# Gate one-hots laid out as pairs of tokens, and modulation blocks multiplied as four column strips with four buffers

## The diff under test

The modulation stage takes four weight buffers instead of two and multiplies each block as four strips of 128 columns, strip `j` into output partitions 32j to 32j + 31; the stationary operand is padded with zeros from 2 to 32 columns. The copy out of PSUM takes 128 partitions x 128 columns, and 24 matmuls against selected columns of the identity turn the rows into columns. In the gates phase the one-hot tensors are laid out as [8 pairs of tokens, 128 keys, 2] instead of [128 keys, 16 tokens], and the matmuls read them accordingly.

```diff
@@ -233,60 +233,70 @@
     nc, d = k.nc, k.dram
     N = DEPTH * 6 * KT // 4
     TILES = DEPTH * 6 * KT
+    NB, STRIP = 4, 32
+    assert N % NB == 0 and STRIP * 4 == P
     with ExitStack() as ctx:
         sb, sem = k.stage(ctx, "mod")
-        cond, silu = sb("cond", [P, KT, 2]), sb("silu", [P, KT, 2])
+        cond, silu = sb("cond", [P, KT, 2]), sb("silu", [P, KT, STRIP])
         bias = sb("bias", [P, TILES, 2])
-        w = sb("w", [P, 2, KT, 4 * P])
-        rows = sb("rows", [2, TILES * P])
+        w = sb("w", [P, NB, KT, 4 * P])
+        rows = sb("rows", [P, N, P])
         out = k.mod[:].rearrange("p l s k g -> p (l s k) g")
-        small, activated = sem("small_loaded"), sem("silu_ready")
-        w_loaded = [sem(f"w{b}_loaded") for b in range(2)]
-        made, taken, turned = [sem(f"row{b}_ready") for b in range(2)], sem("rows_taken"), sem("turned")
+        small, cleared, activated = sem("small_loaded"), sem("silu_cleared"), sem("silu_ready")
+        w_loaded = [sem(f"w{b}_loaded") for b in range(NB)]
+        made, taken = [sem(f"row{b}_ready") for b in range(NB)], [sem(f"row{b}_taken") for b in range(NB)]
+        turned = sem("turned")
         block = ctx.enter_context(nc.Block())
 
         @block.sync
         def _(sp):
             sp.dma_start(cond[:], d["cond"]).then_inc(small, 16)
             sp.dma_start(bias[:], d["b_mod"]).then_inc(small, 16)
-            for b in range(2):
+            for b in range(NB):
                 sp.sem_inc(made[b], 1)
-            with sp.Fori(0, N // 2) as i:
-                for b in range(2):
+            with sp.Fori(0, N // NB) as i:
+                for b in range(NB):
                     sp.wait_ge(made[b], i + 1)
-                    sp.dma_start(w[:, b], d["w_mod"][bass.ds(2 * i + b, 1)].rearrange("o p k n -> p (o k) n")
+                    sp.dma_start(w[:, b], d["w_mod"][bass.ds(NB * i + b, 1)].rearrange("o p k n -> p (o k) n")
                                  ).then_inc(w_loaded[b], 16)
 
         @block.scalar
         def _(act):
             act.wait_ge(small, 32)
-            nc.scalar.activation(silu[:], cond[:], ACT.Silu).then_inc(activated, 1)
+            act.wait_ge(cleared, 1)
+            nc.scalar.activation(silu[:, :, 0:2], cond[:], ACT.Silu).then_inc(activated, 1)
 
         @block.tensor
         def _(pe):
             pe.wait_ge(activated, 1)
-            with pe.Fori(0, N // 2) as i:
-                for b in range(2):
+            with pe.Fori(0, N // NB) as i:
+                for b in range(NB):
                     pe.wait_ge(w_loaded[b], 16 * (i + 1))
-                    pe.wait_ge(taken, 2 * i + b + 1)
+                    pe.wait_ge(taken[b], i + 1)
                     for kt in range(KT):
-                        last = nc.tensor.matmul(k.ps[0:2, b, 0:4 * P], silu[:, kt, :], w[:, b, kt],
-                                                start=(kt == 0), stop=(kt == KT - 1))
+                        for j in range(4):
+                            last = nc.tensor.matmul(k.ps[j * STRIP:(j + 1) * STRIP, b, 0:P], silu[:, kt],
+                                                    w[:, b, kt, j * P:(j + 1) * P],
+                                                    start=(kt == 0), stop=(kt == KT - 1))
                     last.then_inc(made[b], 1)
-            pe.wait_ge(taken, N + 2)
-            for t in range(TILES):
-                last = nc.tensor.transpose(k.ps[:, 2, 2 * t:2 * t + 2], rows[:, t * P:(t + 1) * P],
-                                           k.c("ident")[0:2, 0:2])
+            for b in range(NB):
+                pe.wait_ge(taken[b], N // NB + 1)
+            pick = k.c("ident").rearrange("p (j m) -> p j m", m=STRIP)[:, :, 0:2]
+            for n in range(N):
+                last = nc.tensor.matmul(k.ps[:, 2, 8 * n:8 * (n + 1)].rearrange("p (j g) -> p j g", g=2), rows[:, n],
+                                        pick, start=True, stop=True)
             last.then_inc(turned, 1)
 
         @block.vector
         def _(dve):
-            dve.sem_inc(taken, 2)
-            with dve.Fori(0, N // 2) as i:
-                for b in range(2):
+            nc.vector.memset(silu[:], 0.0).then_inc(cleared, 1)
+            for b in range(NB):
+                dve.sem_inc(taken[b], 1)
+            with dve.Fori(0, N // NB) as i:
+                for b in range(NB):
                     dve.wait_ge(made[b], i + 2)
-                    nc.vector.tensor_copy(rows[:, bass.ds((2 * i + b) * 4 * P, 4 * P)], k.ps[0:2, b, 0:4 * P]
-                                          ).then_inc(taken, 1)
+                    nc.vector.tensor_copy(rows[:, bass.ds(NB * i + b, 1)].rearrange("p o n -> p (o n)"),
+                                          k.ps[:, b, 0:P]).then_inc(taken[b], 1)
             dve.wait_ge(small, 32)
             dve.wait_ge(turned, 1)
             nc.vector.tensor_tensor(out, k.ps[:, 2, 0:2 * TILES].rearrange("p (q g) -> p q g", g=2), bias[:], ALU.add)
@@ -1700,9 +1710,9 @@
         turned = sb("turned", [P, 3, ND])
         scaled = sb("scaled", [P, ND])
         pick = sb("pick", [P, 4, ND], F16)
-        iota = sb("iota", [P, NK, G], F16)
-        hot = sb("hot", [P, NK, G], F16)
-        second, high, low = (sb(n, [P, 2, NK, G], F16) for n in ("second", "high", "low"))
+        iota = sb("iota", [P, G // 2, NK, 2], F16)
+        hot = sb("hot", [P, G // 2, NK, 2], F16)
+        second, high, low = (sb(n, [P, 2, G // 2, NK, 2], F16) for n in ("second", "high", "low"))
         stage = sb("stage", [P, 2, NK, HALF])
         turn_made, turn_taken = sem("turn_ready"), sem("turn_taken")
         hot_ready = [sem(f"one_hot{j}_ready") for j in range(2)]
@@ -1743,9 +1753,9 @@
                                 pe.wait_ge(ps_free[j], 2 * n + q + 1)
                                 for u in range(q * TG, (q + 1) * TG):
                                     o = ps[:, 2 * j + q, (u % TG) * NK:(u % TG + 1) * NK]
-                                    nc.tensor.matmul(o, second[:, j, :, u], high[:, j, :, u], start=True, stop=False)
-                                    last = nc.tensor.matmul(o, second[:, j, :, u], low[:, j, :, u],
-                                                            start=False, stop=True)
+                                    s = second[:, j, u // 2, :, u % 2]
+                                    nc.tensor.matmul(o, s, high[:, j, u // 2, :, u % 2], start=True, stop=False)
+                                    last = nc.tensor.matmul(o, s, low[:, j, u // 2, :, u % 2], start=False, stop=True)
                                 last.then_inc(used[j], 1)
 
         @block.scalar
@@ -1769,7 +1779,8 @@
 
         @block.vector
         def _(dve):
-            nc.vector.tensor_copy(iota[:], bcast(k.c("iota"), 2, [P, NK, G]))
+            for e in range(2):
+                nc.vector.tensor_copy(iota[:, :, :, e], bcast(k.c("iota"), 1, [P, G // 2, NK]))
             for c in range(NDC):
                 dve.wait_ge(turn_made, c + 1)
                 nc.vector.tensor_copy(turned[:, :, c * P:(c + 1) * P],
@@ -1791,7 +1802,8 @@
                         n = (2 * c + b) * PER + g
                         for j in range(2):
                             now = pick[:, :, bass.ds(2 * G * n + G * j, G)]
-                            kind = [bcast(now[:, m], 1, [P, NK, G]) for m in range(4)]
+                            kind = [bcast(now[:, m].rearrange("p (t e) -> p t e", e=2), 2, [P, G // 2, NK, 2])
+                                    for m in range(4)]
                             nc.vector.tensor_tensor(hot[:], iota[:], kind[0], ALU.is_equal)
                             dve.wait_ge(used[j], 2 * n + 2)
                             nc.vector.tensor_tensor(second[:, j], iota[:], kind[1], ALU.is_equal)
```

## What the kernel has to compute

```python
# modulation, for the latent tokens (c) and the context tokens (c_ctx), layer i
mod_p = jnp.split((jax.nn.silu(c_ctx) @ w_mod[i] + b_mod[i])[None, None, :], 6, axis=-1)
mod_s = jnp.split((jax.nn.silu(c) @ w_mod[i] + b_mod[i])[:, None, :], 6, axis=-1)
...
# PEER: every token picks 16 experts in each of 8 heads, i1 and i2 being the two halves of an expert's number
eid = (i1 * N_KEYS + i2).reshape(t, PEER_HEADS * PEER_TOPK)
gate = jax.nn.softmax(cv, axis=-1).reshape(t, PEER_HEADS * PEER_TOPK)
u = jnp.take(u_tab, eid, axis=0)
act = jax.nn.gelu(jnp.einsum('td,ted->te', xb, u).astype(jnp.float32), approximate=False) * gate
vv = jnp.take(v_tab, eid, axis=0)
return jnp.einsum('te,ted->td', act.astype(xb.dtype), vv)
```

## The kernel as it stood

| | before |
|---|---|
| time, median of 3 (lowest to highest) | 6183.04 us (6181.94 to 6185.15) |
| profiled execution: its own time, span | 6180.4 us, 6178.6 us |
| mean granted TensorE clock | 0.871 |
| busy over the span: PE, DVE, ACT, POOL | 81%, 69%, 27%, 14% |
| modulation matmuls: first start, last row copied, first squares of the next stage | 31.65, 214.85, 223.95 us |
| gates phase of layer 0: first matmul, last store issued | 1636.24, 1822.84 us |
| gates phase of layer 1: start of its last matmul | 5030.1 us |
| VectorE, one one-hot operation (L1795, L1797, L1799, L1800) | 1225, 1225, 1225, 1218 ns |
| ScalarE, one read-out of eight tokens (L1764) | 2024 ns |
| 4 MB of gates, issue to landing | 11.1 us |
| 2 MB of modulation weights, issue to landing | 7.8 us |

### Profiler output for the unedited kernel

How to read it: one execution, slowest core, us unless ns; L and a number is a source line. 1 busy time by engine, 2 the same in 40 slices (tenths; PEclk the granted TensorE clock), 3 DMA queues, 4 the chain that set the end, 5 groups by cost and what they waited for, 6 DMA issues and landing times. The chain is left out here.

```text
span 6178.6 us, 78766 instructions
## 1 busy us (share of the span) xinstructions
PE 5017.7 (81%) x27154; PEld 4336.7 (70%) x27154; DVE 4258.4 (69%) x8059; ACT 1682.5 (27%) x2272; POOL 872.4 (14%) x548
## 2 busy tenths in 40 slices
PE   7677767676689999999677777777766679999998
PEld 1266766566458898998566667776765459999997
DVE  0255555439748999999455566555459649999998
ACT  0022222312243333333211122222112343333333
POOL 0000000001003333333000000000001003333432
PEclk9788888888559999999788898898987559999999
DMA  7211101101049999999000000000101159999996
GB/s 266 101 42 35 35 14 38 41 29 46 27 178 380 385 401 397 405 405 355 30 25 21 16 18 25 22 23 25 57 24 37 59 220 401 407 404 400 403 401 256
DMA packets 287008, 1058.65 MB, mean 171 GB/s; under 512 B 24176, under 2 KB 130928, under 8 KB 214256
## 3 DMA queue, kind: packets, MB, share of 16 engines
q0 software_dynamic: 73728, 536.90, 21.5%
q1 hardware_dynamic: 176240, 385.02, 17.2%
q10 hardware_dynamic: 36864, 134.23, 5.6%
HBM read 998.92 MB, written 57.15 MB: 171 GB/s over the span
## 5 line engine op out<-in xcount | busy, mean ns | idle before, releaser
L1911 POOL DMA_INDIRECT dense_ring<-in_peer_uv,rows x512 | 787.1, 1537 | 1921.2 <-DVE dense_total L2041 1209.7
L1925 PE MATMUL psum<-peer_in_hi,dense_u_hi 128*128 128x384 f32 x2048 | 691.8, 338 | 68.6 <-DVE dense_u_lo L2023 68.6
L1925 PE MATMUL psum<-peer_in_hi,dense_u_lo 128*128 128x384 f32 x2048 | 691.4, 338 | 0.0
L1925 PE MATMUL psum<-peer_in_lo,dense_u_hi 128*128 128x384 f32 x2048 | 690.0, 337 | 0.0
L2041 DVE SCALAR_TENSOR_TENSOR dense_total<-dense_ring,dense_scaled,dense_total 128x1024 f32<-128x1024 f32 x508 | 629.0, 1279 | 0.1
L2028 DVE SCALAR_TENSOR_TENSOR dense_ring<-dense_ring,tokens 128x1024 f32<-128x1024 f32 x512 | 623.4, 1218 | 0.0
L1936 PE MATMUL psum<-dense_v_hi,dense_a_lo 128*128 128x512 f32 x1536 | 602.6, 392 | 0.0
L1936 PE MATMUL psum<-dense_v_lo,dense_a_hi 128*128 128x512 f32 x1536 | 602.1, 392 | 0.0
L1936 PE MATMUL psum<-dense_v_hi,dense_a_hi 128*128 128x512 f32 x1536 | 597.8, 389 | 3.7 <-DVE dense_a_lo L2057 3.7
L1617 POOL TENSOR_TENSOR top_w_lo<-top_w,top_w_hi 128x1024 fp32r<-128x1024 f32 x32 | 85.2, 2679 | 3316.9 <-ACTq L1584 3316.8
L1925 PEld LDWEIGHTS psum<-peer_in_hi,dense_u_hi 128*128 128x128 f32 x2048 | 388.0, 189 | 80.4 <-DVE dense_u_lo L2023 70.6
(11 more groups left out here) (357 smaller groups left out, 10092.3 us busy)
## 6 DMA issues: line engine op xcount, KB each, us to landing
dense_u<-in_peer_u SPq DMA_DIRECT2D x256, 512.0 KB, 8.5
dense_v<-in_peer_uv ACTq DMA_DIRECT2D x256, 512.0 KB, 8.9
mod_w<-in_w_mod SPq DMA_DIRECT2D x24, 2048.0 KB, 7.8
gate_matrix<-gate_stage SPq DMA_DIRECT2D x12, 4096.0 KB, 11.1
dense_g<-gate_matrix SPq DMA_DIRECT2D x128, 384.0 KB, 12.0
gdn_w<-in_gdn_w_in SPq DMA_DIRECT2D x48, 512.0 KB, 3.3
ssd_w<-in_ssd_w_in SPq DMA_DIRECT2D x40, 512.0 KB, 3.3
top_w<-in_peer_w_q SPq DMA_DIRECT2D x32, 512.0 KB, 3.9
```

The costliest lines, as they stand in the source:

```text
L1911: nc.gpsimd.indirect_dma_start(out=ring[:, s % RING], out_offset=None, in_=uv_dram, in_offset=bass.IndirectOffsetOnAxis(ap=rows[:, s // NG ...
L1925: last = nc.tensor.matmul(out, w[:, b, cut], parts[x][:, kt], start=(kt == 0 and m == 0), stop=(kt == KT - 1 and m == 2))
```

## A guess before measuring

The prediction took the modulation stage to become bound by weight loads and the gates phase by VectorE: 6183 less 50 less 120 gives near 6013 us; it expected 6015 us, within 5990 to 6070.

## Timing with the edit

Faster: a run takes 2.6% less time than it did.

| | before | after |
|---|---|---|
| time, median (lowest to highest) | 6182.49 us (6170.1 to 6185.15, 4 runs) | 6020.21 us (6008.21 to 6037.57, 4 runs) |
| ratio, 95% interval | | 0.9744 (0.9716 to 0.9771) |
| profiled execution: its own time, span | 6180.4, 6178.6 us | 6037.57, 6035.8 us |
| first squares of the stage after the modulation | 223.9 us | 158.4 us |
| gates phase of layer 0: first one-hot to first load of the experts phase | 1631.2 to 1834.9: 203.7 us | 1569.5 to 1716.0: 146.5 us |

The change saves 162 us of the median. The profiled execution after the change is the longest of its four, so its stages are read each for itself, not by the difference of the two spans.

A forecast was written before the change was run, and what follows sets the result against it.

The forecast's parts named there:

- its 50: Modulation stage: ends near 164 instead of 215 us, about 50 us saved.
- their 120: Gates phases: 24 steps in each of two layers save 2.5 us each, about 120 us.
- the slow matmuls: Gates phase: 1.87 ns a column against 0.83 contiguous, put down to operand elements 32 bytes apart; 4 as pairs.
- a step of 5.1 us: Gates phase: VectorE's four operations and two drains set the step, about 5.1 us instead of 7.65.
- ScalarE's two read-outs: Gates phase: about 4.5 us a step, staying below VectorE's time.
- The rival: Gates phases: VectorE's operations take 2.4 us each on pairs, a step 10 us, kernel near 6246 us; slower given 0.05.
- The four strips: Modulation stage: strips run side by side, so a block's multiply falls far below its load's time.
- The load pace: Modulation stage: estimated 370 GB/s, between 348 and 398, so 2.1 MB take 5.7 us.
- strips that run one after another: Modulation stage: the matrix engine still binds, only some 15 us saved, kernel at 6048 us; no separate chance given.

## Review

### Why the prediction was right

The kernel went from 6182 to 6020 us, where 6015 was forecast within 5990 to 6070. The main cause of the gain is the gates phase: the operands of its matmuls, among them the one that TensorE streams through the array, lay with 32 bytes between their elements, and each matmul of 128 columns took 0.239 us; with pairs of tokens side by side (4 bytes) it takes 0.106 us at the same granted clock of 0.50, and VectorE, not TensorE, sets the pace. That part alone gave 115 us (ratio 0.9808, 0.9786 to 0.9829). The second cause is the modulation stage, which alone gave 60 us (0.9906, 0.9881 to 0.993). The mechanisms were forecast rightly; that the total came within 5 us is partly luck. The modulation gave 10 us or more beyond its 50, the gates some 5 less than their 120, and the two together 13 less than each part alone adds up to.

Point by point:

- The forecast put the slow matmuls down to the distance of the operands' elements, since contiguous operands ran at 0.83 ns a column at the same clock and these at 1.87. This held, and the runs say more: with 16 bytes between elements, in all operands, the matmuls took 0.23 us and the kernel 6134 us; with 32 bytes in the stationary operand alone the matmuls stayed at 0.106 us at that clock (at the full clock 0.064 us, against 0.057) and the kernel took 6031 us. So the stationary operand's distance alone does not cost the time, and the cost goes with the moving operand's. No run strides the moving operand alone, so that the slow pace needs both is not excluded. The Trainium skill's page SBUF — State Buffer (section Door 1: The DMA port swizzle, the note on cachelines) says that accesses run at full bandwidth while consecutive ones fall into one line of 16 bytes and pay when they cross into a new one; the runs agree at 4 bytes (0.106 us), 16 (0.23 us) and 32 (0.239 us). If the note's figure of 8 two-byte elements is read as a step that is still free, the runs differ: that step is 16 bytes, and it cost nearly as much as 32.
- VectorE, which makes the one-hots of 16 tokens in a step, was to keep its rate and set a step of 5.1 us. It kept the rate (1.22 us an operation), and it sets the step, but the step took 5.36 us on average. The 5.1 us hold for every second step, which begins after 0.21 us of idle time; the others, the first of each pass through the loop, begin after 0.6 to 1.0 us that no wait explains. The trace before has the same idle time (22.5 us before 48 steps), so the missing term could have been read there. The two gates phases gave 57 and 59 us (203.7 to 146.5 and 204.7 to 146.0) where 60 each were forecast. ScalarE's two read-outs of a step, put at 4.5 us, take 2 x 2.02 by the trace before; they stayed below VectorE's step, as forecast.
- The rival, that VectorE would lose its rate on pairs and the kernel end near 6246 us, did not come true: 2048 elements take 1.22 us in either layout.
- The four strips were to run side by side. They do: a block's multiply, which has as many columns in all as before, fell from 7.0 us to 1.95 us at the full clock, 3.6 times. The Trainium skill's page TensorE: Matmul & The Clock Gate (section Measured speedup vs the span model) has 2.38 times for three strips of 32 columns; the trace's 3.6 for four is in line with side-by-side work.
- The mis-sized term was the modulation's saving, 50 us. The load pace was taken as 370 GB/s, between two rows; with four loads queued it was 422 GB/s, 4.9 us a block instead of 5.7, and the next stage began 65.6 us earlier in the profiled execution. In the other direction, the sum left out that turning the rows takes 10.4 instead of 7.2 us, at a granted clock of 0.50 (0.85 before).
- That strips and buffers work together was right, but their shares were not known: strips with two buffers had the next stage begin at 182 us, four buffers with whole blocks at 208 us, both together at 158 us, neither at 224 us. With two buffers a load is asked for only once a block is multiplied, and the loads, at 350 GB/s, set the pace (5.9 us a block); with whole blocks TensorE binds (6.9 us a block). What the forecast took for strips that run one after another, some 15 us saved with TensorE still binding, is what four buffers with whole blocks gave, 224 - 208.5.
- The stage savings in the traces, 65.6 for the modulation, 57 and 59 for the two gates phases, come to about 181 us, and the two parts, each run alone, to 175; the medians of the whole change give 162. Stages that the change doesn't touch took 4 to 15 us more in the trace after it: 4 between the modulation and the first gates phase, 15 and 6 in the two layers' experts phases, 14 in the stage between (layer 1's token mixer and what stands around it). That last one spreads over 25 us among eight traces, so this may be chance; it stays open.

### What to carry to other kernels

Look at the pace of matmuls by the distance of their starts, and divide by columns: where it is far from the pace of contiguous operands at the same granted clock, look at the layout of the moving operand first. How close the elements come matters: pairs (4 bytes) did it here, groups of eight (16 bytes) did almost nothing, and VectorE made either at 1.22 us an operation. Where a multiply has few output partitions and its weights come as a stream of large loads, try strips of output partitions together with more buffers: here either alone left the other bound (42 and 15 us saved, 65 together). When the engine that bound a loop becomes twice as fast, forecast the step from the next engine, with the idle time at the loop's turn: VectorE's operations and drains gave 5.1 us here, with the turn it was 5.36.

### What the runs showed of the hardware that was not expected

- The granted clock stayed at 0.50 (1.2 GHz) while strided matmuls followed each other without a gap, 60.00 of 60 us busy with 16 bytes between elements; with pairs, busy 33.7 of 60 us, it was 0.70 on average. The whole blocks of the modulation, as busy (158.7 of 160 us with four buffers), had 1.00. A busy engine in the records is not always one that is granted the full clock.
- A float16 weight load of 128 columns with 32 bytes between elements, 0.16 to 0.17 us long, hid behind matmuls that start every 0.106 us at the half clock. At the full clock the matmuls started every 0.064 us, against 0.057 us with 4 bytes between elements.
- One queue with loads of 2 MB moved 350 GB/s with two buffers and 422 GB/s with four, TensorE waiting for loads in both. The DMA engines were 92% and 99% busy, so their rate while busy differed as well.
